# Five of eight final weighted sums as diagonal matmuls on TensorE

### What is the reference?

```python
moe = routed_experts(hn, expert_id, expert_w, ...)   # einsum("nk,nkd->nd", expert_w, y_asg), k = 2
h = h + moe
out = rms_norm(h, final_norm_g)                      # h / sqrt(mean(h*h) + eps) * g
```

### What does the change do?

Five tiles (0, 1, 3, 5 and 6) get their sum in PSUM. ScalarE writes for each of them two 128x128 matrices with a weight of each token on the diagonal, as its first work after the loop, ahead of its table load. TensorE then adds `I*h`, `diag(w0)*y0` and `diag(w1)*y1` in two banks per tile, in halves of 512 columns; four tiles have banks of their own, the fifth takes the banks of tile 0 after that has been scaled. ScalarE squares, and VectorE scales, these five tiles from PSUM. VectorE makes the sums of tiles 2, 4 and 7 as before, between its scalings, in a fixed order.

```diff
@@ -59,6 +59,8 @@
 DIV, DIV_BITS = 565, 14
 assert all((STRIDE * k * DIV) >> DIV_BITS == STRIDE * k // MOD for k in range(MOD))
 QD = D // 4
+Z_PE = (0, 1, 3, 5, 6)
+Z_BANK = (0, 2, 4, 6, 0)
 HF = F // 2
 OOB = 4096
 
...
@@ -370,6 +375,9 @@
 
     def quarter(q):
         return slice(256 * q, 256 * q + 256)
+
+    def z_banks(i):
+        return ps[:, Z_BANK[i]:Z_BANK[i] + 2, :].rearrange("p b c -> p (b c)")
 
     def split8(ap):
         return ap.rearrange("p (k c) -> p k c", c=P)
...
@@ -843,10 +851,20 @@
                         y_copy(s, par)
 
 
+        for i, t in enumerate(Z_PE):
+            for k in range(2):
+                nc.scalar.activation(diag[:, k, i, :], ident[:], ACT.Copy, scale=wk[:, k, t:t + 1]).then_inc(diag_done, 1)
         load_table(ACT.Sqrt)
+        z_dve = 0
         for t in range(NT):
-            act.wait_ge(z_done, t + 1)
-            own.step(nc.scalar.activation(f_sq[:], ys[:, t, 0, :], ACT.Square, accum_out=stat[:, 0, FC + t:FC + t + 1]))
+            if t in Z_PE:
+                act.wait_ge(zp_done, Z_PE.index(t) + 1)
+                z = z_banks(Z_PE.index(t))
+            else:
+                z_dve += 1
+                act.wait_ge(z_done, z_dve)
+                z = ys[:, t, 0, :]
+            own.step(nc.scalar.activation(f_sq[:], z, ACT.Square, accum_out=stat[:, 0, FC + t:FC + t + 1]))
             nc.scalar.activation(stat[:, 1, FC + t:FC + t + 1], stat[:, 0, FC + t:FC + t + 1], ACT.Sqrt, bias=eps[:],
                                  scale=1.0 / D).then_inc(froot, 1)
 
...
@@ -1211,21 +1229,30 @@
         def f_out(t):
             dve.wait_ge(froot, t + 1)
             step(v.reciprocal(stat[:, 2, FC + t:FC + t + 1], stat[:, 1, FC + t:FC + t + 1]))
-            v.scalar_tensor_tensor(out=ys[:, t, 1, :], in0=ys[:, t, 0, :], scalar=stat[:, 2, FC + t:FC + t + 1],
+            z = z_banks(Z_PE.index(t)) if t in Z_PE else ys[:, t, 0, :]
+            v.scalar_tensor_tensor(out=ys[:, t, 1, :], in0=z, scalar=stat[:, 2, FC + t:FC + t + 1],
                                    in1=g_fin_b[:], op0=ALU.mult, op1=ALU.mult).then_inc(o_done, 1)
 
-        dve.wait_ge(g3_in, 16)
-        for t in range(NT):
+        def z_sum(t):
             dve.wait_ge(h_full[t], 16)
             dve.wait_ge(ys_full[t], 32)
             step(v.scalar_tensor_tensor(out=ys[:, t, 0, :], in0=ys[:, t, 0, :], scalar=wk[:, 0, t:t + 1],
                                         in1=h_in[:, t, :], op0=ALU.mult, op1=ALU.add))
             v.scalar_tensor_tensor(out=ys[:, t, 0, :], in0=ys[:, t, 1, :], scalar=wk[:, 1, t:t + 1], in1=ys[:, t, 0, :],
                                    op0=ALU.mult, op1=ALU.add).then_inc(z_done, 1)
-            if t >= 1:
-                dve.wait_ge(z_done, t + 1)
-                f_out(t - 1)
-        f_out(NT - 1)
+
+        dve.wait_ge(g3_in, 16)
+        f_out(0)
+        z_sum(2)
+        f_out(1)
+        z_sum(4)
+        dve.wait_ge(z_done, 1)
+        f_out(2)
+        f_out(3)
+        z_sum(7)
+        dve.wait_ge(z_done, 3)
+        for t in range(4, NT):
+            f_out(t)
 
 
     @block.tensor
...
@@ -1458,6 +1485,34 @@
                         turn_hid(s)
                         down(s)
 
+
+        def z_half(i, b):
+            return ps[:, Z_BANK[i] + b, :]
+
+        def z_keep(i):
+            pe.wait_ge(h_full[Z_PE[i]], 16)
+            for b in range(2):
+                mm(z_half(i, b), ident[:], h_in[:, Z_PE[i], half(b)], start=True, stop=False)
+
+        def z_add(i):
+            pe.wait_ge(diag_done, 2 * i + 2)
+            pe.wait_ge(ys_full[Z_PE[i]], 32)
+            for b in range(2):
+                for k in range(2):
+                    ins = mm(z_half(i, b), diag[:, k, i, :], ys[:, Z_PE[i], k, half(b)], start=False, stop=k == 1)
+            ins.then_inc(zp_done, 1)
+
+        pe.wait_ge(diag_done, 1)
+        for i in range(4):
+            z_keep(i)
+        z_add(0)
+        z_add(1)
+        z_add(2)
+        pe.wait_ge(o_done, 1)
+        z_keep(4)
+        z_add(3)
+        z_add(4)
+
     block_cm.__exit__(None, None, None)
```

More of the change, by code:

```diff
@@ L235, in trunk @@
     stage = at("stage", [P, NC, D], F32, ST)
+    diag = at("diag", [P, 2, len(Z_PE), P], F32, ST)
     r = Bump(SM, SM + 6624)
@@ L345, in trunk @@
     z_done = sem("z_done")
+    zp_done = sem("zp_done")
+    diag_done = sem("diag_done")
     froot = sem("froot")
```

### What did one profiled run look like?

One profiled execution on the slowest core, in us unless ns is written; L12 is line 12 of the kernel. 1 busy time (PEld: TensorE's weight loads), 2 busy tenths in 40 slices (PEclk: granted clock), 3 DMA queues, 4 the chain that ended last, 5 costly groups with the idle time before them and its releaser, 6 DMA issues.

```text
span 1041.7 us, 33608 instructions
## 1 busy us (share of the span) xinstructions
PE 889.8 (85%) x10073; PEld 656.3 (63%) x10074; DVE 730.7 (70%) x1057; ACT 486.3 (47%) x929; POOL 353.7 (34%) x368
## 2 busy tenths in 40 slices
PE   4999999999559999379999998999879996898910
PEld 3999999999138888346666665656445663555500
DVE  5389888988882332777878886878558783575848
ACT  6511111000452222247777776767547673565723
POOL 1422222200340000035666664646335551444510
PEclk8999999999779998589999999999889998989865
DMA  7811110000154332965949999999999999999976
GB/s 252 305 41 41 60 40 0 9 12 2 59 204 155 113 110 97 385 240 212 384 154 367 408 408 407 407 407 408 407 406 407 407 407 408 406 407 407 406 288 276
DMA packets 85303, 268.69 MB, mean 258 GB/s; under 512 B 12440, under 2 KB 20816, under 8 KB 85280
## 3 DMA queue, kind: packets, MB, share of 16 engines
q1 hardware_dynamic: 77504, 251.47, 62.6%
q0 software_dynamic: 7776, 16.94, 4.5%
HBM read 249.74 MB, written 22.94 MB: 262 GB/s over the span
## 4 chain that ended last, share of the span: by engine, by line
PE 58%; DMA 27%; DVE 8%; issue 3%; ACT 2%; SPq 1%; DVEq 1%; ACTq 0%; POOL 0%; POOLq 0%
DMA raw<-in_w_up 13%; PE ps L1410 12%; PE ps L1237 10%; PE ps L1238 10%; PE ps L1239 10%; DMA raw<-in_w_down 9%; PE ps L1436 6%; DMA raw<-in_w_gate 3%; PE ps L1393 2%; PE ps L1339 2%; DVE mix L906 2%; PE ps L1246 1%; PE ps L1387 1%; PE ps L1413 1%; SPq L431 1%
## 5 line engine op out<-in xcount | busy, mean ns | idle before, releaser
L1410 PE MATMUL ps<-gate_cur,xt 128*32 128x256 f32 x1264 | 320.3, 397 | 25.9 <-DVE up_cur L1167 22.4
L1413 PE MATMUL ps<-raw,xt 128*32 (+1 forms) x1264 | 321.0, 398 | 0.0
L1411 PE MATMUL ps<-up_cur,xt 128*32 128x256 f32 x1264 | 320.3, 398 | 0.0
L1412 PE MATMUL ps<-up_cur,xt 128*32 128x256 f32 x1264 | 320.3, 397 | 0.0
L1167 DVE COPY up_cur<-raw 128x1024 f32 (+1 forms) x240 | 158.7, 709 | 114.0 <-DMA raw<-in_w_up 77.4
L776 ACT COPY gate_cur<-raw 128x512 f32 (+1 forms) x320 | 184.0, 619 | 73.7 <-DMA raw<-in_w_gate 67.4
L1410 PEld LDWEIGHTS ps<-gate_cur,xt 128*32 128x32 f32 x1264 | 133.9, 113 | 133.9 <-DVE up_cur L1167 30.3
L1173 DVE COPY down_cur<-raw 128x1024 f32 (+1 forms) x316 | 200.6, 697 | 4.4 <-PE ps L1436 0.6
L906 DVE SCALAR_TENSOR_TENSOR mix<-a_buf,chan_sb,mix 128x1024 f32 x120 | 167.9, 1399 | 16.9 <-DVE mix L906 0.2
L595 POOL DMA_INDIRECT y_rows<-y_sb,sidx_cur x79 | 94.7, 1199 | 202.1 <-ACT y_sb L801 198.0
L1237 PE MATMUL ps<-xn_hi,wi_hi 128*128 128x346 f32 (+1 forms) x480 | 155.2, 323 | 0.6 <-DVE xn_lo L876 0.6
(11 more groups left out here) (208 smaller groups left out, 1222.0 us busy)
## 6 DMA issues: line engine op xcount, KB each, us to landing
raw<-in_w_gate SPq DMA_DIRECT2D x128, 512.0 KB
raw<-in_w_up SPq DMA_DIRECT2D x128, 512.0 KB
raw<-in_w_down SPq DMA_DIRECT2D x128, 512.0 KB
stage<-in_w_in SPq DMA_DIRECT2D x20, 512.0 KB, 4.3
ys<-y_rows SPq DMA_DIRECT2D x16, 512.0 KB, 9.8
x_in<-in_x SPq DMA_DIRECT2D x8, 512.0 KB, 4.6
stage<-in_w_out SPq DMA_DIRECT2D x8, 512.0 KB, 9.4
x_res<-in_x SPq DMA_DIRECT2D x8, 512.0 KB, 5.0
```

The costliest lines, as they stand in the source:

```text
L1410: mm(ps[32:64, par, 0:HF], x_k, gate_cur[q][:, j, :], start=start, stop=stop)
L1411: mm(ps[64:96, par, 0:HF], x_k, up_cur[q][:, F * j:F * j + HF], start=start, stop=stop)
L1412: mm(ps[96:P, par, 0:HF], x_k, up_cur[q][:, F * j + HF:F * j + F], start=start, stop=stop)
L1413: ins = mm(ps[0:32, par, 0:HF], x_k, gate_of(base, q, j), start=start, stop=stop)
```

### How long did it take before?

| | |
|---|---|
| median of 3 runs | 1043.67 us (1043.38 to 1043.95) |
| the profiled execution | 1043.46 us, span 1041.7 us |
| busy: PE, VectorE, ScalarE | 889.8, 730.7, 486.3 us |
| granted TensorE clock, mean | 0.915 of full speed |
| last scatter lands, first load of `ys` issued | 1000.5 us |
| first sum on VectorE starts | 1005.45 us |
| idle time of VectorE before it | 13.18 us, ended by the load of `ys` |
| DMA from 1010 to 1025 us | 411 to 419 GB/s |

### What happened to the run time?

The kernel needs nearly the same time, 0.34% more.

The changed kernel takes 1046.85 us (median of 15 runs, 1043.88 to 1048.71) against 1043.38 us of the kernel before in the same session (15 runs, 1040.93 to 1045.53): ratio 1.0034, 95% interval 1.0023 to 1.0045. It is slower by about 3.5 us. One execution of each kernel was profiled. The profiled execution took 1046.07 us, 2.6 us more than that of before. Up to the first load of `ys` the two traces agree: it is issued at 1000.66 us after and 1000.48 before. The loss comes behind that point.

A forecast was written before the change was run, and what follows sets the result against it. VectorE was taken to bound the kernel before; ten sum passes off save about 13 us, nearly all given back as it idles from 1005 to 1018, leaving 1.1 us. Predicted 1042.6 us, range 1040.6 to 1045.8.

The forecast's parts named there:

- the gain of 1.1 us: Whole kernel: what stays of the 13 us taken off VectorE after its idling, 1.1 us.
- where PE starts: Behind the expert loop: PE waits only for ScalarE's first diagonal matrix, free at 1003.1, and starts at about 1003.4 us.
- The clock: PE's first matmuls behind the loop: five to six us at the low level, costing 2.7 us.
- The way the prediction named for a slower kernel: PE's first twelve matmuls and longer at low clock, 1.7 us each; end 6 us or more later; slower chance 0.18.
- The rest of the sum: From PE's start to VectorE's end: matmuls 10.6 us, clock 2.7, root 1.5, VectorE 19.3; end at 1037.5 us.
- Twelve matmuls with the clock's cost: Ahead of the first finished tile: eight residual and four tile 0 matmuls, 10.6 us, plus 2.7 us for the clock.
- VectorE's eight scalings and three sums: VectorE after tile 0's root: scalings with reciprocal 1.45 us each, sums 2.57 each, 19.3 us, ending at 1037.5.
- PE's remaining work: PE's other 18 matmuls end near 1032.5 us, about a microsecond before they would hold VectorE up.
- the expected gain: VectorE after the expert loop: ten of sixteen sum passes taken off, about 13 us.
- this exchange: VectorE's gain of 13 us is nearly all given back by its wait for tile 0; 1.1 us stays.
- second side: VectorE idles from 1005 to 1018 us, until tile 0 stands and its root is done.

### Why was the prediction wrong?

**The main cause.** The changed kernel is 0.34% slower because the first finished tile now depends on PE, and PE comes out of the expert loop late: it walks 17 half trips that run no work, and issues its first matmul 14.46 us after its last one in the loop. With PE's loop alone cut from 48 to 40 trips, which still covers all slots in use, PE started 4.6 us earlier counted from the load of the experts' rows, and the kernel took 0.999 of the time before (0.9981 to 0.9999) instead of 1.0034. That is the gain of 1.1 us which the prediction had put down to the change as it was.

**The step that failed: where PE starts.** The prediction said that PE may start only after ScalarE's first diagonal matrix, and so starts at about 1003.4 us. It took ScalarE's 8.94 idle microseconds after the loop as the delay of the start, and PE as free. The matrix was ready at about 1003.8, but PE started at 1008.45. A matmul put straight behind PE's loop, waiting for nothing, started 14.35 us after PE's last work; with ScalarE's matrices ready 9 us earlier PE started no earlier. So the start was set by PE's own way out of the loop. Of the 5.05 us between the forecast start and the measured one, 4.6 are due to that way; the rest is the time of the first matrix and a start of ScalarE 0.25 us later in this trace.

The trace of the kernel before held the answer. PE had no work behind the loop there, so no row of its timeline showed when it was out, but the rows of its loop's branch did. PE's stand first, ScalarE's second (durations in ns, then the starts of the first and the last in us):

```profile
L1445 PEldq COMPARE_BRANCH  x48: 82/220/229, 470.8 to 1008.0; - x48
L826 ACTq COMPARE_BRANCH  x48: 48/63/65, 471.8 to 1003.1; - x48
```

ScalarE left the loop at 1003.1, which the prediction used, and PE at 1008.0, which it didn't. A skipped half trip took ScalarE 0.54 us and PE 0.92 us in the changed kernel. Most of the difference lies in the branches: two tests in each, of 45 ns on ScalarE and 208 ns on PE. Why PE's branches are the longer ones no run here shows.

The Trainium skill, in "Advanced Engine Details and Errata", section "Control Flow Timing", puts a compare-and-branch at about 108 ns and a plain branch at about 51 ns. The trace agrees for neither engine: its rows of a compare-and-branch last 45 ns on ScalarE and 208 ns on PE. Each skipped half trip is two tests, so an estimate from the section's figures alone, two compares and two branches, is 0.32 us; both engines measured well above it, with 0.54 and 0.92 us, and the measurement decides.

**The clock: right in kind, a little too dear.** The prediction took five to six microseconds at the low level and 2.7 us for them. In the profiled execution the granted clock was 0.50 from PE's start at 1008.45 to about 1011.8, 3.4 us, and cost 1.6 us: the first eight matmuls took 8.77 us, and 7.13 with all loops cut to 40 trips, where they ran with the clock high. In the run with PE's loop cut it stayed low for 5.9 us (the step from loads 0.85 us apart to loads 0.43 apart came between 1010.94 and 1011.69, PE having started at 1005.66), and the same eight matmuls took 10.06 us, 2.9 more than with the clock high; in the run with ScalarE's loop cut it stayed low for about 5.7 us. So the forecast of 2.7 us for five to six at the low level was right in size for those two traces, and the shorter stay in the changed kernel's trace was not foreseen. The way the prediction named for a slower kernel, a clock that stays low through the first twelve matmuls, happened in no traced execution. The Trainium skill, in "TensorE: Matmul & The Clock Gate", Part 1, says that the array idles at 1.2 GHz and gets 2.4 GHz through sustained activity; the trace agrees, with 0.50 before the first residual and 1.00 from 1015 us on.

**The rest of the sum held.** Twelve matmuls with the clock's cost were put at 13.3 us and took 12.3 (1008.45 to 1020.75), the clock's smaller cost being the difference; from there to the reciprocal of tile 0 1.5 us were forecast and 1.55 measured; VectorE's eight scalings and three sums were put at 19.3 us and took 18.88 (1022.30 to 1041.18). With the start 5.05 us late and 1.0 and 0.4 us given back, the forecast end of 1037.5 becomes the measured 1041.2. That PE's remaining work stays just off the path was right too: the root of tile 6 was written at 1037.6, 0.7 us before VectorE came to it.

**Where the expected gain went.** Ten passes of 1.28 us were taken off VectorE, and it had nothing to do until tile 0 stood: it was idle from about 1005, when the rows of tile 0 had landed, to 1022.30. The kernel before used that time for sums. The prediction saw this exchange and only had its second side 3.7 us too short. Part of that idle time is also due to the order in which VectorE's work is written, with the scaling of tile 0 ahead of VectorE's own three sums. In the kernel before, the sum of tile 2 started at 1012.83 without waiting for a load, so its rows had landed by then, ten microseconds before VectorE's first work in the changed kernel. The sum is 2.6 us of VectorE's work. No run here put it first, so what that would give back is not shown.

### What carries over to other kernels?

Work that is moved to another engine starts when that engine's instruction stream gets there, not when its inputs are ready; an engine with no work behind a loop has no row in the timeline that tells when it is out of it. The rows of the loop's own branch tell it: read the start of the last one for each engine, under the source line of its loop, before giving that engine work. Where a loop has a fixed number of trips and skips the unused ones, the skipped trips cost a different time on each engine. Before the first result of a stage is made to depend on an engine, ask what that engine did in the microseconds before: both its control flow and its clock come due there.

### What did the runs show of the hardware?

- A skipped half trip took 0.54 us on ScalarE and 0.92 us on PE, for the same two tests in the program; a compare-and-branch lasted 45 ns on ScalarE and 208 ns on PE.
- With all loops cut to 40 trips, PE waited 3.45 us for a load with its clock high before. The granted clock was 0.58 from 1005 to 1010 us, a stretch that holds the end of that wait and the first matmuls behind it, and from the first of the next four matmuls to the square of their tile it took 6.5 us instead of 3.7.
- From PE's first matmul to the step up, the low level lasted 3.4 us in the trace of the changed kernel and 5.9 and 5.7 us in those with PE's and with ScalarE's loop cut, for the same matmuls.
- VectorE's scaling took 1284 ns with its tile in PSUM and 1284 ns with it in SBUF; ScalarE's square took 1019 ns from PSUM and 1052 ns from SBUF.
